# Depthwise convolution on TensorE in a decoder trunk: 8 time phases and five loaded tap matrices a group, in place of 4 phases and nine matrices built on VectorE

### What does this kernel compute?

```python
h = rms_norm(x, mix_norm_g[l])
proj = h @ w_in[l]
a, gl, u_pool, g_conv, g_pool = jnp.split(proj, split_at, axis=-1)
yc = a * jax.nn.sigmoid(gl)                          # (B, S, 512)
yc = causal_dwconv(yc, conv_dw_w[l]) + conv_dw_b[l]  # 31 taps, one filter a channel
yc = jax.nn.silu(layer_norm(yc, conv_ln_g[l], conv_ln_b[l]))
yc = yc @ w_conv_out[l]
zp = multiscale_pool(u_pool)                         # trailing means over 2, 4, 8, 16
yp = jnp.einsum("bsgc,gcd->bsgd", zp, w_pool_grp[l]).reshape(b, s, d) * pool_scale[l]
x = x + (jax.nn.sigmoid(g_conv) * yc + jax.nn.sigmoid(g_pool) * yp) @ w_out[l]
...
# then cross-attention into 256 memory tokens, and a gated MLP with a 3-tap convolution
```

### Which lines change?

The 128 partitions of a group now hold 16 channels times 8 phases, with 128 columns; there are 32 groups, taken in pairs, and five matrices a group. The matrices are made on the host and loaded from memory as float32, cast to bfloat16 on the way, one DMA of 128x1280 values for each pair into one of six buffers, 16 a pass. The convolution's bias is added by VectorE from PSUM into float32, and ScalarE makes the sum's inputs (a copy and a square) from that. The copies into and out of phases are 32 each in place of 16, of half the size; so are the `Silu` activations. The LayerNorm sum of a pair is two matmuls of 256 columns in place of one of 512. The diff, cut (index offsets of the vectors, and `j=4` to `j=NPH` in views, are left out):

```diff
-NVL = 212
-NV = 440
-NG = 16
-NTAP = 9
-TWG = NTAP * 4
+NVL = 260
+NV = 536
+NPH = 8
+NC = 128 // NPH
+NG = 32
+NB = T // NPH
+NTAP = 5
+NHALO = NTAP - 1
+NPAIR = NG // 2
+NTW = 6
...
 def prep_taps(inp):
-    out = np.zeros((2, NG, 32, 4, NTAP, 4), np.float32)
+
+
+    out = np.zeros((2, NG, NC, NPH, NTAP, NC, NPH), np.float32)
+    ch = np.arange(NC)
     for l in range(2):
-        w = inp["conv_dw_w"][l].reshape(31, NG, 32)
-        for j in range(4):
+        w = inp["conv_dw_w"][l].reshape(31, NG, NC)
+        for j in range(NPH):
             for m in range(NTAP):
-                for jo in range(4):
-                    lag = 4 * m + jo - j
+                for jo in range(NPH):
+                    lag = NPH * m + jo - j
                     if 0 <= lag <= 30:
-                        out[l, :, :, j, m, jo] = w[30 - lag]
-    return np.ascontiguousarray(out.transpose(2, 3, 0, 1, 4, 5).reshape(128, 2 * NG * TWG))
+                        out[l, :, ch, j, m, ch, jo] = w[30 - lag].T
+    return np.ascontiguousarray(out.reshape(2, NPAIR, 2, 128, NTAP * 128).transpose(0, 1, 3, 2, 4).reshape(2, NPAIR, 128, 2 * NTAP * 128))
...
+        TW = [GBt[:, 4 * T + i * 256 * NTAP:4 * T + (i + 1) * 256 * NTAP] for i in range(3)]
+        TW += [arena(41216, 256 * NTAP, BF16)]
+        TW += [F[i][:, 0:128 * NTAP].bitcast(BF16) for i in range(2)]
...
-                    mm = pe.matmul(PS[bank_of["lnsum", p]][:], ONESP, SQB[g % 4][:], g == 0, g == NG - 1)
-                    if g == NG - 1:
+                    both = SQB[g % 4][:].rearrange("p (t e n) -> p t e n", t=2, e=2)
+                    for e in range(2):
+                        mm = pe.matmul(PS[bank_of["lnsum", p]][:, 0:2 * NB], ONESP[:], both[:, :, e, :], g == 0 and e == 0, g == NPAIR - 1 and e == 1)
+                    if g == NPAIR - 1:
                         mm.then_inc(*pe_sums.up(("lnsum", p)))
...
-                def conv_group(g):
-                    out = opened_next(("cv", p, g), act_tiles)
-                    tw = tap_tile(p, g)
-                    pe.wait_ge(dve_tiles, ("tap", p, g))
+                def conv_pair(g):
+                    out = opened_next(("cv", p, g), dve_tiles)
+                    tw = TW[g % NTW]
+                    pe.wait_ge(tap_full[g % NTW], (p, g))
                     pe.wait_ge(pool_tiles, ("halo", p))
-                    pe.wait_ge(cv_full[g], p)
-                    for m in range(NTAP):
-                        mm = pe.matmul(out[:, 0:256], tw[:, m * 128:(m + 1) * 128], CV[g][:, 8 - m:264 - m], m == 0, m == NTAP - 1)
+                    for e in range(2):
+                        cv = CV[2 * g + e]
+                        pe.wait_ge(cv_full[2 * g + e], p)
+                        for m in range(NTAP):
+                            col = (e * NTAP + m) * 128
+                            mm = pe.matmul(out[:, e * NB:(e + 1) * NB], tw[:, col:col + 128], cv[:, NHALO - m:NHALO - m + NB], m == 0, m == NTAP - 1)
                     mm.then_inc(*pe_sums.up(("cv", p, g)))
...
-                            for r in range(4):
-                                pe.wait_ge(ac_full[4 * kc + r], p)
-                            rhs = A_[kc].rearrange("p (j n) -> p j n", j=4)[:, :, s * 128:(s + 1) * 128]
+                            for r in range(8):
+                                pe.wait_ge(ac_full[8 * kc + r], p)
+                            rhs = A_[kc].rearrange("p (j n) -> p j n", j=NPH)[:, :, s * NB // 2:(s + 1) * NB // 2]
...
-                def conv_group(g):
-                    bias = vcol(LB + 8 + g)
-                    src = ps(("cv", p, g))[:, 0:256]
-                    act.wait_ge(pe_sums, ("cv", p, g))
+                def conv_pair(g):
+
+                    act.wait_ge(dve_tiles, ("cv", p, g))
                     if g >= 4:
                         act.wait_ge(pe_sums, ("lnsum", p, g - 4))
-                    act.activation(SQB[g % 4][:, 0:256], src, AF.Identity, bias=bias, scale=1.0)
-                    act.activation(SQB[g % 4][:, 256:512], src, AF.Square, bias=bias, scale=1.0).then_inc(*act_tiles.up(("ys", p, g)))
-                    if g >= 7:
-                        act.wait_ge(dve_tiles, ("zp", p, 2 if g < 11 else 3))
-                        if hf == 0:
-                            act.wait_ge(pool_tiles, ("uph", p, 2 if g < 11 else 3))
-                    act.activation(YCB[g], src, AF.Identity, bias=bias, scale=1.0).then_inc(*act_tiles.up(("cv", p, g)))
+                    act.activation(SQB[g % 4][:, 0:256], YCP[g], AF.Copy)
+                    act.activation(SQB[g % 4][:, 256:512], YCP[g], AF.Square).then_inc(*act_tiles.up(("ys", p, g)))
...
-                    for r in range(4):
-                        g = 4 * q + r
-                        act.activation(YS[g], YCB[g], AF.Silu, bias=vcol(LB + 40 + g), scale=vcol(LB + 24 + g)).then_inc(*act_tiles.up(("silu", p, g)))
+                    for r in range(8):
+                        g = 8 * q + r
+                        act.activation(YS[g], YCB[g], AF.Silu, bias=vcol(LB + 72 + g), scale=vcol(LB + 40 + g)).then_inc(*act_tiles.up(("silu", p, g)))
...
-                def tap_matrix(g):
-
-                    tw = tap_tile(p, g)
-                    out = tw.rearrange("p (m i j) -> p m i j", m=NTAP, j=4)
-                    m_ap = MASK.rearrange("p (i j) -> p i j", j=4).unsqueeze(1).to_broadcast([128, NTAP, 32, 4])
-                    tv = TAPt[:, (l * NG + g) * TWG:(l * NG + g + 1) * TWG]
-                    w_ap = tv.rearrange("p (m j) -> p m j", j=4).unsqueeze(2).to_broadcast([128, NTAP, 32, 4])
-                    dve.wait_ge(mask_full, "mask")
-                    dve.wait_ge(tap_full, "taps")
-                    if g >= 6:
-                        dve.wait_ge(pe_sums, ("cv", p, g - 3))
-                    dve.tensor_tensor(out, m_ap, w_ap, ALU.mult).then_inc(*dve_tiles.up(("tap", p, g)))
...
+                def conv_pair(g):
+
+                    src = ps(("cv", p, g))[:, 0:2 * NB].rearrange("p (e n) -> p e n", e=2)
+                    out = YCP[g].rearrange("p (e n) -> p e n", e=2)
+                    bias = VEC[:, LB + 8 + 2 * g:LB + 10 + 2 * g].unsqueeze(2).to_broadcast([128, 2, NB])
+                    dve.wait_ge(pe_sums, ("cv", p, g))
+                    if g >= 7:
+                        dve.wait_ge(dve_tiles, ("zp", p, 2 if g < 11 else 3))
+                        if hf == 0:
+                            dve.wait_ge(pool_tiles, ("uph", p, 2 if g < 11 else 3))
+                    dve.tensor_tensor(out, src, bias, ALU.add).then_inc(*dve_tiles.up(("cv", p, g)))
                     if 3 <= g <= 5:
                         pool_step(2, g - 3)
-                    elif g == 6:
+                    if g == 5:
                         pool_end(2)
-                    elif 7 <= g <= 10:
-                        pool_step(3, g - 7)
-                    elif g == 11:
-                        pool_end(3)
+                    if 6 <= g <= 9:
+                        pool_step(3, g - 6)
+                        if g == 9:
+                            pool_end(3)
...
+                def load_taps(g):
+
+                    if g >= NTW:
+                        pool.wait_ge(pe_sums, ("cv", p, g - NTW))
+                    pool.dma(TW[g % NTW], taps[l, g]).then_inc(*tap_full[g % NTW].up((p, g)))
+
                 used(p, "agl0")
                 used(p, "agl1")
                 if p > 0:
                     pool.wait_ge(pe_sums, ("res", p - 1, MIX, 0, 0))
                 if l == 0:
                     pool.wait_ge(dve_tiles, ("h", p, MIX, 7, 1))
+                pool.wait_ge(dve_tiles, ("h", p, MIX, 7, 1))
+                for g in range(NTW):
+                    load_taps(g)
...
+                    for g in ((0,), (1, 2), (3, 4), (5,))[u]:
+                        load_taps(g + NTW)
                 used(p, "m0")
+                for g in range(6, NPAIR - NTW):
+                    load_taps(g + NTW)
...
                     sp.wait_ge(dve_tiles, ("a", p, c, 1))
-                    for r in range(4):
-                        g = 4 * c + r
-                        sp.dma(CV[g][:, 8:264], GLU[c][32 * r:32 * r + 32, :]).then_inc(*cv_full[g].up(p))
+                    for r in range(8):
+                        g = 8 * c + r
+                        sp.dma(CV[g][:, NHALO:NHALO + NB], GLU[c][NC * r:NC * (r + 1), :]).then_inc(*cv_full[g].up(p))
...
-                    q, r = divmod(g, 4)
+                    q, r = divmod(g, 8)
                     sp.wait_ge(act_tiles, ("silu", p, g))
-                    sp.dma(A_[q][32 * r:32 * r + 32, :], YS[g]).then_inc(*ac_full[g].up(p))
+                    sp.dma(A_[q][NC * r:NC * (r + 1), :], YS[g]).then_inc(*ac_full[g].up(p))
...
```

More of the change, by code:

```diff
@@ L101, in phase_cols @@
 def phase_cols(v):
-    return np.repeat(v.reshape(NG, 32), 4, axis=1).T
+    return np.repeat(v.reshape(NG, NC), NPH, axis=1).T
 def prep_vecs(inp):
@@ L108, in prep_vecs @@
```

(111 more changed lines are left out.)

11 lines of the change are left out of this document (1 added, 10 removed).

### What does the profiler show before the change?

How to read it: one execution, slowest core, us unless ns; L and a number is a source line. 1 busy time by engine, 2 the same in 40 slices (tenths; PEclk the granted TensorE clock), 3 DMA queues, 4 the chain that set the end, 5 groups by cost and what they waited for, 6 DMA issues and landing times.

```text
span 3972.9 us, 54543 instructions; the slowest of 8 cores (3946.6 to 3972.9 us)
## 1 busy us (share of the span) xinstructions
PE 3792.8 (95%) x17818; PEld 1779.1 (45%) x18176; DVE 2580.2 (65%) x3384; ACT 1924.1 (48%) x3811; POOL 184.8 (5%) x379
## 2 busy tenths in 40 slices
PE   6999999999899999999989999999999999999998
PEld 2444444444444445444444444544444444454443
DVE  3648765487555876559665487564876559655677
ACT  3545444454444544446444464444644455453544
POOL 1000010000000000000010000100000000000000
PEclk9999999999999999999999999999999999999999
DMA  7653353434852336333574524535257423362343
GB/s 136 128 85 67 70 97 74 85 70 77 169 117 48 65 67 118 63 61 62 110 147 100 99 52 85 99 66 92 54 110 156 106 51 75 64 116 55 59 77 72
DMA packets 108802, 348.08 MB, mean 88 GB/s; under 512 B 11888, under 2 KB 46960, under 8 KB 83952
## 3 DMA queue, kind: packets, MB, share of 16 engines
q0 software_dynamic: 41760, 275.11, 39.1%
q1 hardware_dynamic: 66768, 69.46, 6.1%
HBM read 586.05 MB, written 16.78 MB: 152 GB/s over the span
## 4 chain that ended last, share of the span: by engine, by line
PE 69%; DVE 16%; issue 7%; DMA 4%; ACT 3%; SPq 1%; DVEq 0%; another core or an unknown queue 0%; ACTq 0%; POOL 0%; POOLq 0%
PE ps L199 69%; DVE F L215 7%; DVE GB L215 3%; DMA AR<-AR 2%; DVE X L205 2%; DVE F L210 2%; DMA RING<-wst 1%; DVE H L215 1%; DVE SQ L205 1%; ACT RS L202 1%; DVE F L205 1%; DVE AR L205 1%; ACT AR L202 1%; SPq L224 1%; ACT F L202 0%
## 5 line engine op out<-in xcount | busy, mean ns | idle before, releaser
L199 PE MATMUL ps<-H,RING 128*128 128x512 bf16 x10052 | 2241.6, 380 | 51.8 <-DMA RING<-wst 22.1
L199 PEld LDWEIGHTS ps<-H,RING 128*128 128x128 bf16 x10240 | 1001.7, 98 | 1252.1 <-issue 67.0
L199 PE MATMUL ps<-AR,RING 128*128 128x512 bf16 x4755 | 1072.1, 382 | 35.6 <-DVE F L205 29.4
L202 ACT ACTIVATE AR<-ps 128x512 bf16<-128x512 f32 (+1 forms) x1040 | 587.5, 598 | 619.3 <-PE ps L199 615.6
L215 DVE SCALAR_TENSOR_TENSOR F<-AR,VEC,F 128x1024 f32<-128x1024 bf16 (+1 forms) x576 | 687.7, 1194 | 108.3 <-ACT F L202 67.6
L199 PEld LDWEIGHTS ps<-AR,RING 128*128 128x128 bf16 x4864 | 478.1, 99 | 616.1 <-issue 54.2
L205 DVE TENSOR_TENSOR X<-ps,X 128x512 f32<-128x512 f32 x512 | 341.4, 685 | 282.0 <-PE ps L199 279.7
L202 ACT ACTIVATE SQ<-X 128x512 bf16<-128x512 f32 x384 | 240.5, 629 | 567.4 <-DVE X L205 565.3
L202 ACT ACTIVATE GB<-F 128x1024 bf16<-128x1024 f32 (+1 forms) x224 | 206.9, 937 | 339.4 <-DVE F L215 339.2
L224 POOL DMA_DIRECT2D RING<-wst x280 | 148.2, 531 | 3473.5 <-PE ps L199 3390.0
L202 ACT ACTIVATE GB<-ps 128x512 bf16<-128x512 f32 x240 | 139.1, 599 | 322.5 <-PE ps L199 315.3
(11 more groups left out here) (79 smaller groups left out, 1883.3 us busy)
## 6 DMA issues: line engine op xcount, KB each, us to landing
RING<-wst POOLq DMA_DIRECT2D x184, 1024.0 KB, 10.1
RING<-wst POOLq DMA_DIRECT2D x64, 704.0 KB, 8.2
RING<-wst POOLq DMA_DIRECT2D x32, 768.0 KB, 6.6
AR<-AR SPq DMA_DIRECT2D x256, 64.0 KB, 4.2
X<-xT SPq DMA_DIRECT2D x64, 256.0 KB, 12.6
yT<-X SPq DMA_DIRECT2D x64, 256.0 KB, 16.2
AR<-xT SPq DMA_DIRECT2D x40, 256.0 KB, 8.9
WX<-wst POOLq DMA_DIRECT2D x8, 1280.0 KB, 17.8
```

Source lines behind the costliest of these rows:

```text
L199: return Counted() if self.h is None else self.h.matmul(out, lhsT=lhsT, rhs=rhs, start=start, stop=stop)
L202: return Counted() if self.h is None else self.h.activation(out=out, in_=in_, func=func, **kw)
```

### What were the times without the change?

| | before |
|---|---|
| time, median of 3 runs | 3981.77 us (3968.17 to 4493.51) |
| profiled execution | 3974.42 us |
| its span, slowest core | 3972.9 us (cores 3946.6 to 3972.9) |
| TensorE busy | 3792.8 us, 95% |
| VectorE busy | 2580.2 us, 65% |
| ScalarE busy | 1924.1 us, 48% |
| GpSimd's DMA queue (weights) | 41760 packets, 275.11 MB, 39.1% of 16 engines |
| sync DMA queue (x, y, phases) | 66768 packets, 69.46 MB, 6.1% of 16 engines |
| products of mask and taps on VectorE | 128, 750 ns each at the median |
| chain that ended last | PE 69%, DVE 16%, issue 7%, DMA 4%, ACT 3% |

### What was expected?

The prediction took TensorE to bound the kernel at the convolution. Matmuls minus 42 us, and copies in, way back and taps plus 26, made some 16 to 20 us less: 3962 us, from 3925 to 4005.

### What happened to the run time?

Slower: a run takes 3.8% more time than it did.

The changed kernel is slower: 4132.61 us at the median (4113.65 to 4359.94), 1.0383 times the kernel before, 95% interval 1.0322 to 1.0444. Its profiled execution took 4127.57 us, its slowest core (core 0) 4126.0 us. In three of the four experiments cores 0 to 3 ran at a granted clock of 0.93, with the kernel before too, so all kernels are compared by the median span of cores 4 to 7 of their profiled execution: 3968.4 us before, 4113.7 us after. That median moves with the chip and the execution: the kernel before had 3943 to 3962 us beside the first three experiments (one chip, three executions) and 3950 to 3992 us beside the fourth (another chip, five executions). So differences under some 20 us are not read from it.

What follows compares the result with a forecast made beforehand.

Steps and rivals of the forecast that it cites:

- the price of the loads: Taps from memory share a queue with the weights; now and then a pair waits for them: plus 6 us.
- The copies into phases: Ahead of the convolution, the first pair needs two copies: 0.6 us more a pass, plus 4 us over the passes.
- The matmuls: Convolution on TensorE: 128-column matmuls at 0.065 us, 10.4 us a pass in place of 15.7, minus 42 us over 8 passes.
- The way back: Copies out of phases, ahead of the pointwise matmuls: 32 take 19.3 us, a new wait of about 2 us, plus 16 us.
- the chain through two engines: VectorE and ScalarE at the convolution: neither ends a wait of TensorE there; no time was added for them.
- The rival named in the prediction: Weight loads cost 98 ns each without overlap, taking all the columns save; waits stay: 4015 us, no chance of its own.

Runs made afterwards that it cites:

- the first three experiments: Changed kernel without tap loads, 3965.8 us; kernel before with the tap loads alone, 4042.0 us; changed kernel with WX loaded behind the taps, 4057.4 us.
- the fourth: Kernel before with tap matrices loaded and every copy into and out of phases cut in two: 4119.2 us on cores 4 to 7, 1.0345 times the kernel before.

### Why was the prediction wrong?

The prediction was 3962 us with a range to 4005; the kernel took 4132.61 us. The main cause of the loss: 16 tap loads of 320 KB a pass fill the DMA engines at the moment when the input is copied into phases, and TensorE waits for the copies, then for taps, and then runs for a time at the lower clock. Without its tap loads the changed kernel took 3966 us in place of 4114, which is the time of the kernel before (3968 us; all by the median of cores 4 to 7, which moves by some 20 us between chips and executions). What TensorE waited for, as the mean of these four cores in us; "in" are the copies into phases, "out" those out of phases, ahead of the pointwise matmuls (core 4 lacks the same 358 matmul records in every row, so its busy time is a little low throughout):

| kernel | time | in | out | taps | ScalarE | TensorE busy |
|---|---|---|---|---|---|---|
| before | 3968 | 26 | 2 | 0 | 15 | 3805 |
| changed | 4114 | 102 | 13 | 36 | 45 | 3800 |
| changed, without its tap loads | 3966 | 18 | 12 | 0 | 51 | 3767 |
| changed, `WX` loaded behind the taps | 4057 | 44 | 15 | 37 | 48 | 3796 |
| before, taps loaded as in the changed one | 4042 | 71 | 0.5 | 13 | 15 | 3827 |
| the same, and every copy cut in two | 4119 | 96 | 31 | 16 | 15 | 3847 |

From the third row to the second, the loads cost the changed kernel 84 us of waits for the copies in, 36 us of waits for taps, and 33 us of slower matmuls, less 7 us for ScalarE. In the kernel of 4 phases the loads, at the same places and with 90% of the bytes, cost half as much, 74 us. The change also doubles the number of copies, and in the kernel of 4 phases with the loads that cost 77 us more: 25 us of waits on the way in, 31 us on the way out, and 20 us of slower matmuls. The changed kernel lost 39 us more on the way in and 23 us more to taps by its loads than the kernel of 4 phases did; how much of this is due to the number of copies stays open.

- **The step that failed: the price of the loads.** The prediction said that taps share a queue with the weights and that a pair would now and then wait, 6 us in all. The loads cost 148 us. The waits for taps alone were 28 to 43 us on these cores, and they were the smaller part. Missed altogether was what the loads do to other transfers: TensorE waited 108 to 124 us for copies, in place of 23 to 30. In one pass, while the copies were issued, the queue with the loads took 99.3% of the 16 engines (32.6% before), and a copy landed 16.3 us after its issue in place of 2.2. A mean DMA share below 50% over the span hid that: just ahead of the copies the profile before had the engines at 0.95 already, and another 2 MB of taps with `WX` behind them pushed that work into the copies' time. Moving only the 1280 KB load of `WX` behind the taps gave back 56 us.
- **The copies into phases: right only without the loads.** One more copy ahead of the first pair was put at 0.6 us a pass from the issue time, 4 us in all (eight times 0.6 is 4.8). Without the loads the waits on the way in were 3 to 30 us on the four cores, against 23 to 27 before, so that no added wait is seen. With the loads the price of a copy is not its issue but its turn on full engines: 32 issues of one pass took 31.4 us with the loads and 21.3 us without.
- **The matmuls: right in direction and near in sum, with luck.** The forecast took 0.065 us for a 128-column matmul with its own weights, and 42 us saved. The trace has ten in 0.56 us, 0.056 us each, so weight loads with records of 98 ns each do overlap one another. By that pace the saving would be an estimated 54 us (15.7 minus 9.0 us a pass, eight times), but TensorE's busy time fell by 41 us on core 5 once the tap loads were out (3810 to 3769 us), and by 38 us on average over the four cores; where the rest went was not traced. The Trainium skill, "TensorE: Matmul & The Clock Gate", section "Back-to-back issue gap", has about 81 ns for a 128-column matmul in a sustained stream of load and matmul; the trace differs, with 56 ns at full clock, and the measurement decides.
- **The way back: the wait was sized right by two errors that cancel.** The prediction had the last of 32 copies issued 27 us after the last LayerNorm sum, TensorE at the pointwise matmuls 28.9 us after it, and 16 us of new waits in all. The waits were 9 to 16 us over the eight cores (0 to 3 before). But in the pass looked at (core 5) the last copy was issued 30.4 us after the sum, and TensorE came only after 32.5 us, as it had waited 3 us for ScalarE on the way. Where ScalarE did not hold it up, in the kernel of 4 phases with cut copies, the wait was 27 to 34 us.
- **Put at nothing: the chain through two engines.** The prediction said that neither VectorE nor ScalarE ends a wait of TensorE at the convolution. But the input of a LayerNorm sum now passes VectorE and then ScalarE, and TensorE waits 15 to 22 us for it, where it did not wait before. ScalarE also parks gate tiles between 32 `Silu` pieces in place of 16, and TensorE waits 15 us longer for these. With these two, what the smaller matmuls save is gone even without loads.
- **Left out: the clock.** TensorE executed the same 18432 matmuls in 3808 us with the loads and in 3769 us without (core 5). These 39 us come from matmuls at the lower clock level, 1.2 GHz: behind waits of 5.5 and 4.4 us for copies the mean granted clock of a stretch was 0.78 on core 0, against 1.00 in the same place before, and the mean over the run was 0.974 with the loads and 0.991 without. The gain of the matmuls was thus paid back a second time.

The balance on core 5, 153 us from before to after: idle time 156 us more, of which copies 85, taps 43 and ScalarE 30, less 3 elsewhere; busy time 2 us less, as the matmuls' 41 us and the clock's 39 us cancel.

The rival named in the prediction, weight loads that do not overlap, is refuted by the 0.056 us. It gave 4015 us for a reason that the trace does not have (and by its own terms, no saving and 26 us of waits on 3982 us, it comes to 4008). Three things stay open. The cut of the copies was not tried without the loads, so its price on free engines is not known. How much of that price is the number of copies and how much their 256-byte rows is not known either; both were changed together in every run. And that first taps loaded earlier, or as bfloat16 in memory, would avoid the loss was not tried.

### What carries over to other kernels?

When a change adds a transfer, read the DMA share of the stretch into which it will fall, not of the span, and look at what else is issued right behind it, on any queue: short copies that an engine waits for pay for what is ahead of them on the engines. Here one load of 1280 KB moved behind the taps gave back 56 us. A finer cut of such copies has a price of its own: with the loads it cost 77 us in the kernel of 4 phases, and 31 us of that stood at the way out of phases, where no tap load was under way. And a loss by waiting on TensorE can be larger than the wait, since the work right behind it may run at the lower clock: here 39 us of slower matmuls for 104 us of added idle time (core 5, the changed kernel with its loads against without).

### What was not expected of the hardware?

- Ten pairs of a weight load and a 128-column matmul took 0.56 us: 0.056 us each, about half of the 0.109 us of a 256-column matmul before, though each load has a record of 98 ns.
- VectorE's gated product, which reads at a step of the number of phases and writes out phase by phase, took 1.06 us with 8 phases against 0.69 with 4, for the same 128x512 values from PSUM (the rows below are before and after). The product that reads phases back from PSUM did not slow down (685 and 686 ns).

```profile
1546.62 0.69 DVE L205 TENSOR_TENSOR AR<-ps,GB 128x512 bf16<-128x512 f32 x1 [5.78 <-ACT GB L202]
```

```profile
1613.50 1.06 DVE L210 TENSOR_TENSOR AR<-ps,GB 128x512 bf16<-128x512 f32 x1 [1.84 <-ACT GB L207]
```

- Copies in 256-byte rows took more of the DMA engines than in 512-byte rows, for the same 1.05 MB and with twice the packets. One pass's copies into phases (core 5) took 18.0% of the 16 engines over 23 us before (1542 to 1565), which is 4.1 us of all 16, and 23.9% over 28 us in the changed kernel without loads (1547 to 1575), which is 6.7 us. The lines of the sync queue in these two windows (packets, MB, share):

```profile
q1 hardware_dynamic: 2304, 1.05, 18.0%
```

```profile
q1 hardware_dynamic: 4608, 1.05, 23.9%
```
